# Mix loads on GpSimd's queue, three banks for the first mix, VectorE's products first, and empty budget behind each granule and block load

## The chip, the cores and the metric

One Trainium2 chip; the same program runs on its 8 cores, one batch element of 2048 tokens on each (plus 16 meta tokens). The time is the device time of the slowest core, in microseconds (us).

## The reference, cut to what matters

```python
u = rms_norm(h, pre_mix_g)              # h: 2064 x 1024
p = u @ w_in                            # 1024 -> 7168: glu (2048), q, k, v (3072), gates (2048)
gates = sigmoid(p[..., o4:] + gate_b);  g_conv, g_attn = split(gates)
y = depthwise_conv31(a * sigmoid(gate)) + dw_b
y_conv = silu(layer_norm(y)) @ w_conv_out
# attention, 16 heads of 64, blocks of 128 queries over all keys before them:
z = q @ k.T / 8;  r = reversed cumsum of softplus(z);  a = exp(z - r)
y_attn = (a @ v) @ w_attn_out
h = h + rms_norm((g_conv * y_conv + g_attn * y_attn) @ w_o)
u = rms_norm(h);  a, b = split(u @ w_ffn_in);  f = (silu(a) * b) @ w_ffn_out      # 1024 -> 2 x 2816 -> 1024
h = h + rms_norm(f)
```

## The kernel before, in words

Two parts follow each other: a plan (`make_plan`, the list `PLAN`) up to the end of the attention, and a tail (`tail_plan`, the list `TAIL`) of mix, output projection and FFN. Each engine walks the same list and runs the items that are its own, in order; so the list is at once the order of TensorE (PE), VectorE (DVE), ScalarE (ACT), GpSimd (POOL) and of the DMA queues of SyncE (SP), ScalarE and GpSimd.

**The plan.** The attention is 128 units (8 pairs of heads x 16 query blocks, the blocks rising in even pairs and falling in odd ones). A unit has block number i and 16 + 128 (i + 1) keys. Per unit: PE makes z in chunks (item Z, L1445 and L1449), ACT a sigmoid (`om`, L1080), DVE two running products over the keys (item SC, L1285) and two differences (item MU, L1294), SP two transposing DMAs (L871) into `aT`, and every second unit PE multiplies by v (item AV, L1465), ACT copies (YV, L1183) and stores the result to `ya_d` (YO, L1169). `om` and `aw` have three buffers.

All other work of this part is filler, laid between the chunks of the units: projections for the next pair, and one script of three stages, `conv_script` (glu and the convolution, L1509), `ln_script` (layer norm in 16 granules of 128 tokens) and `co_script` (32 products with w_conv_out and 32 gates). A granule of `ln_script` is: load `yg` (LL, POOL queue, L1003), copy and square on ACT (LC, LQ), sums on PE (piece `ls`, L1518), their evacuation on ACT (L1139), four small POOL operations (LP: L1042, L1044, L962, L964), two small DVE ones (LD: L1336, L1338), a broadcasting product on PE (piece `lb`, L1523), two DVE operations (E5: L1347, L1350), eight Silu pieces on ACT (LS, L1199) and a store. One and a half gate products go with each. `co_script` works on one block `ycs` of 512 tokens with a single buffer: after each fourth product the next block is loaded (CL, POOL queue, L1031).

`make_plan` gives each element of filler a cost (`elem_cost`: 0.88 for four matmuls, 1.0 for a GAP, which emits nothing). The sum of all costs is spread over the units 13 to 116 in proportion to their keys plus 40; so a GAP takes budget and leaves a stretch of attention without filler.

**The first mix.** `mx` jobs (eight products of `wat` with `yab`, block GO[0]) are filler in the units 121 to 125. All use PSUM bank 5: a new one first flushes what is pending, PE waits for the multiplication of the one before (L1267, out of PSUM) and DVE adds (L1274). After the last unit come the eight products of MX 1 (L1428), with the last two AV and YV between them. The operands are loaded on SP's queue: four blocks `yab` (L853) and 32 tiles `gtL` (L847, four buffers). SP therefore waits, between its transposes, for `ev6`, for `mix_done`, and for the store of the attention's results (`st_ya`) before the loads of the YV items 57, 59 and 61.

**The tail.** `MX` 2 and 3 with the first output projection and norm between them, then four groups g of 512 tokens: eleven steps D1 (FFN in; PE L1617 and L1621, ACT Silu L1249, DVE product L1396), four D2 (FFN out, L1634, then ACT square, POOL root, DVE L1405 and L1408, store L922). Between the D1 of group g stand the items of the next group's projection and norm: S (PE, L1593), P1 (ACT L1226, POOL, DVE L1375 and, with the residual `h` loaded on SP at L917, L1379), P2 (ACT L1234, POOL, DVE L1385) and P3 (PE transposes L1600, copy on ACT or DVE L1390). SP issues the weight slabs (L835), each behind a wait for the step that frees its buffer, the residual loads and the stores, in the order of `TAIL`.

## Time and profile before

| | us |
|---|---|
| median of 3 runs | 2035.77 (1938.71 to 2074.0) |
| the profiled execution | 1922.15 |
| its span, slowest core (core 2) | 1920.6 |
| its spans, all cores | 1897.3 to 1920.6 |

The stages stand in the trace of core 2 at about: norm 0 to 46 us, attention with projections and convolution to 640, with layer norm 640 to 940, with the convolution's output to 1180, the last units with the first mix to 1262, the remaining mix to 1353, FFN to the end. The pages' shares are of the span; "PEclk" is the clock that TensorE was granted, as a fraction of full speed, and the idle time in a row is that of the engine just before the instructions of the row, followed by what ended it.

### The profile page before, as it was taken

The page shows a single profiled execution, that of the slowest core. Times are in us where ns is not written, and L with a number is a line of the kernel's source. Part 1 is how long each engine was busy: PE and PEld are TensorE (multiplying, and loading weights), DVE is VectorE, ACT ScalarE, POOL GpSimd, SP SyncE. Part 2 cuts the span into 40 slices and gives each one's busy share as a digit, 9 for nine tenths or more (in the row PEclk, how much of TensorE's full clock was granted, in tenths as well). Part 3 has the DMA queues.
Part 4 walks back from the last instruction along what each step waited for, and adds up shares of the span by engine and source line. Part 5 has one row for each costly group of instructions (what it writes and reads, how often), then busy time and mean ns, then how long its engine had stood idle before and what let it go on. Part 6 is the DMA issues. An engine that isn't in the chain of part 4 may idle for free.

```text
span 1920.6 us, 29242 instructions; the slowest of 8 cores (1897.3 to 1920.6 us)
## 1 busy us (share of the span) xinstructions
PE 1527.0 (80%) x10472; PEld 711.3 (37%) x10472; DVE 1247.3 (65%) x913; ACT 741.2 (39%) x1189; POOL 257.5 (13%) x351
## 2 busy tenths in 40 slices
PE   3578996998987874476398686569899989989998
PEld 2334442443453432133234233223334434434443
DVE  3899996899997875778689699946322232232222
ACT  4644443444443467876554344102211121121110
POOL 3211000001001042533300100001110010010000
PEclk9789997999998997678699788777789999999999
DMA  7598989868959897958996968896775342352231
GB/s 164 102 131 102 148 128 133 113 108 113 165 103 141 154 151 131 179 115 151 159 167 141 149 158 188 205 280 201 205 210 142 143 175 97 137 183 99 99 110 44
DMA packets 483262, 279.51 MB, mean 146 GB/s; under 512 B 408736, under 2 KB 445728, under 8 KB 474672
## 3 DMA queue, kind: packets, MB, share of 16 engines
q1 hardware_dynamic: 347872, 192.15, 45.1%
q0 software_dynamic: 99024, 55.06, 21.6%
q10 hardware_dynamic: 36224, 30.42, 6.1%
q8 instruction: 88, 1.44, 0.3%
q14 instruction: 54, 0.44, 0.1%
...
## 4 chain that ended last, share of the span: by engine, by line
PE 53%; DMA 13%; DVE 12%; issue 10%; ACT 5%; SPq 4%; POOL 2%; ACTq 1%; DVEq 0%; POOLq 0%
PE pp L1570 13%; PE pp L1634 8%; PE pp L1617 8%; PE pp L1621 7%; DVE om L1285 5%; PE pp L1509 5%; DVE aw L1294 4%; SPq L871 3%; PE pp L1593 3%; PE pp L1445 3%; DMA aT<-aw 3%; DMA ycs<-ycs_d 2%; DMA h<-x 2%; PE pp L1465 2%; PE pp L1494 2%
## 5 line engine op out<-in xcount | busy, mean ns | idle before, releaser
L1285 DVE TENSOR_TENSOR_SCAN om<-om,ones 128x144 f32<-128x144 f32 (+15 forms) x256 | 618.2, 2445 | 67.9 <-ACT om L1080 67.5
L1080 ACT ACTIVATE om<-pp 128x832 f32<-128x832 f32 (+12 forms) x352 | 294.2, 840 | 465.6 <-PE pp L1445 253.8
L1294 DVE TENSOR_TENSOR aw<-om 128x144 bf16<-128x144 f32 (+15 forms) x256 | 321.3, 1296 | 25.1 <-DMA aT<-aw 25.1
L1396 DVE TENSOR_TENSOR hT<-pp,sl 128x512 bf16<-128x512 f32 x88 | 60.2, 690 | 247.8 <-PE pp L1621 231.2
L1617 PE MATMUL pp<-u2T,wsl 128*128 128x512 bf16 x704 | 180.7, 403 | 28.7 <-DVE hT L1396 24.6
L1621 PE MATMUL pp<-u2T,wsl 128*128 128x512 bf16 x704 | 174.6, 393 | 0.0
L1570 PE MATMUL pp<-uT,wq 128*128 128x512 bf16 (+1 forms) x576 | 139.8, 383 | 41.8 <-ACT uT L1089 14.4
L1249 ACT ACTIVATE sl<-pp 128x512 f32<-128x512 f32 x88 | 52.5, 597 | 278.7 <-PE pp L1617 275.9
L1634 PE MATMUL pp<-wfo,hT 128*128 128x512 bf16 x704 | 152.6, 379 | 4.2 <-DVE hT L1396 4.2
L1465 PE MATMUL pp<-aT,vp 128*64 128x256 bf16 (+1 forms) x1280 | 90.7, 295 | 76.6 <-DMA aT<-aw 76.3
L1570 PE MATMUL pp<-uT,wsl 128*128 128x512 bf16 (+1 forms) x640 | 134.4, 352 | 13.9 <-ACT ys L1146 5.4
L1509 PE MATMUL pp<-ubf,Dg 64*64 64x512 bf16 x1984 | 123.5, 388 | 23.2 <-ACT al L1115 9.8
L1445 PE MATMUL pp<-kp,qp 64*128 64x416 bf16 (+12 forms) x704 | 126.8, 361 | 17.7 <-ACT om L1080 17.5
L1617 PEld LDWEIGHTS pp<-u2T,wsl 128*128 128x128 bf16 x704 | 71.0, 102 | 120.0 <-issue 55.3
L962 POOL TENSOR_SCALAR st<-st 128x1 f32<-128x1 f32 x48 | 18.1, 378 | 683.4 <-ACT sqj L1226 314.6
L1465 PEld LDWEIGHTS pp<-aT,vp 128*64 128x64 bf16 x1280 | 71.2, 121 | 99.8 <-issue 97.4
L1405 DVE SCALAR_TENSOR_TENSOR tmpA<-pp,st,gbcC 128x1024 f32<-128x1024 f32 x16 | 20.5, 1284 | 132.4 <-POOL st L964 132.4
L1621 PEld LDWEIGHTS pp<-u2T,wsl 128*128 128x128 bf16 x704 | 71.2, 101 | 91.0 <-issue 22.8
L1634 PEld LDWEIGHTS pp<-wfo,hT 128*128 128x128 bf16 x704 | 68.6, 98 | 88.2 <-issue 6.1
L1570 PE MATMUL pp<-uT,gaw 128*128 128x512 bf16 x256 | 76.4, 444 | 30.7 <-ACT lst L1139 25.7
L1570 PE MATMUL pp<-ycs,wco 128*128 128x512 bf16 x256 | 71.0, 418 | 31.8 <-DMA ycs<-ycs_d 31.8
L1570 PEld LDWEIGHTS pp<-uT,wq 128*128 128x128 bf16 x576 | 49.8, 102 | 108.6 <-issue 69.9
...
## 6 DMA issues: line engine op xcount, KB each, us to landing
...
```

The costliest lines, as they stand in the source:

```text
L871: e.dma_start_transpose(out=aT[k % 2][:, 0:i + 2, h, cs:cs + 128], in_=aw[u % 3][:, h, b:E + 112]).then_inc(tr[u % 3], 16)
L1080: e.activation(out=om[s][:, :, b + off:b + off + w], in_=ppv(n % 2)[:, :, 0:w], func=AF.Sigmoid, scale=-0.125).then_inc(om_done, 1)
L1285: e.tensor_tensor_scan(out=keys, data0=keys, data1=ones1[:, 0:1].to_broadcast([128, n]), initial=1.0, op0=ALU.mult, op1=ALU.mult).then_inc ...
L1294: e.tensor_tensor(out=aw[u % 3][:, h, b:E], in0=om[u % 3][:, h, b + 1:E + 1], in1=om[u % 3][:, h, b:E], op=ALU.subtract).then_inc(mu_done, 1)
L1396: e.tensor_tensor(out=hT[:, hc, :], in0=bank(2 * fi + 1)[:, :], in1=sl[fi][:], op=ALU.mult).then_inc(f_dve, 1)
L1445: ins = e.matmul(ppv(n % 2)[:, h, 0:w], qp[p % 2][64 * h:64 * h + 64, 128 * i:128 * i + 128], kp[p % 2][64 * h:64 * h + 64, off:off + w], ...
L1465: ins = e.matmul(bank(4)[64 * h:64 * h + 64, c0:256], vp[p % 2][:, kb, 64 * h:64 * h + 64], aT[k % 2][:, kb, h, c0:256], start=kb == 0, st ...
L1509: ins = e.matmul(bank(6 + half)[64 * tb:64 * tb + 64, :], Dg[64 * half:64 * half + 64, j, :], ubf[c % 2][64 * half:64 * half + 64, t0:t0 + ...
L1570: ins = e.matmul(bank(bb)[:, :n], w[:, kc, ws], src[:, kc, us], start=kc == 0, stop=kc == KC - 1)
L1617: ins = e.matmul(bank(2 * fi)[:, :], wsl5[b][:, kc, fi * 128:(fi + 1) * 128], u2T[g % 2][:, kc, :], start=kc == 0, stop=kc == KC - 1)
L1621: ins = e.matmul(bank(2 * fi + 1)[:, :], wsl5[b][:, kc, 256 + fi * 128:256 + (fi + 1) * 128], u2T[g % 2][:, kc, :], start=kc == 0, stop=kc ...
L1634: ins = e.matmul(pp[pi][:, 512 * s:512 * s + 512], hT[:, hc, 128 * tt:128 * tt + 128], wfo[:, hc, 512 * s:512 * s + 512], start=hc == 0, s ...
```

## The change

It has six edits.

1. The loads of `yab` and the first 20 tiles `gtL` move from SP's queue to GpSimd's, at the same places of `PLAN` (new semaphores `ld_mp`; tiles 20 to 31 stay on SP in the tail, on `ld_mx`). GpSimd also takes over the waits in front of them.
2. `mx` jobs take the next of the three banks 5, 6 and 7 as the other filler does, and DVE's part of one is flushed after 400 keys of scanned work instead of when the next begins (1400 stays the threshold for `lb`).
3. A GAP (cost 1.0, no work) behind each of the 16 `ls` pieces.
4. Three GAPs instead of one behind each of the seven block loads CL 1 to 7.
5. `tail_plan`: no norm item in the first D1 step of a group, two in the next six, then one.
6. A second order of the tail, `VTAIL`, for DVE and SP: D2 of the last tile of groups 0 to 2 comes behind D1 step 0 of the next group.

```diff
@@ -146,7 +146,7 @@
         if b % 2:
             s += gate()
         if b < NG:
-            s += pieces_of(("ls", b))
+            s += pieces_of(("ls", b)) + [("GAP",)]
         if b == NG - 1:
             assert not gates
             s += [("GW", f) for f in range(3)]
@@ -177,7 +177,7 @@
         if 12 <= n < 16:
             s.append(("CW", n - 8))
         if n % 4 == 3 and n < 31:
-            s += [("CL", n // 4 + 1), ("GAP",)]
+            s += [("CL", n // 4 + 1), ("GAP",), ("GAP",), ("GAP",)]
         if n + 2 < 32:
             s += pieces_of(co_job(n + 2, "gc"))
             if 12 <= n + 2 < 16:
@@ -233,7 +233,7 @@
     def scanned(u):
 
         work[0] += nkeys(u)
-        while pend5 and work[0] - pend5[0][1] >= 1400:
+        while pend5 and work[0] - pend5[0][1] >= (1400 if pend5[0][0][0] == "lb" else 400):
             flush5()
         while pendg and work[0] - pendg[0][1] >= 1400:
             flushg()
@@ -274,11 +274,7 @@
             if job[0] in ("pq", "pk", "pv"):
                 while any(j[0] == "nt" for j in pend6):
                     flush6()
-            if job[0] == "mx":
-                while pend5:
-                    flush5()
-                use = [5]
-            elif job[0] == "lb":
+            if job[0] == "lb":
                 while pend5:
                     flush5()
                 while ("ls", job[1]) in pend6:
@@ -496,7 +492,7 @@
             plan.append(("D1", g, s, 0))
             if g == 0:
                 plan.append(("wfo", s, 0, 0))
-            take = 2 if s < 6 else 1
+            take = 0 if s == 0 else 2 if s < 7 else 1
             plan += nxt[:take]
             nxt = nxt[take:]
         for tt in range(4):
@@ -505,6 +501,14 @@
             nxt = nxt[1:]
         plan += nxt
     return plan
+
+
+def vector_order(tail):
+
+    order = [it for it in tail if not (it[0] == "D2" and it[1] < 3 and it[2] == 3)]
+    for g in range(3):
+        order.insert(order.index(("D1", g + 1, 0, 0)) + 1, ("D2", g, 3, 0))
+    return order
 
 
 def build_program():
@@ -753,7 +759,7 @@
                 use = [6, 7] if job[0] == "cv" else [bk[job]]
                 free_n[job] = [held[b] for b in use if b in held]
                 if job[0] == "mx":
-                    held[5] = (mx_rd, job[2] + 1)
+                    held[bk[job]] = (mx_rd, job[2] + 1)
                     continue
                 for b in use:
                     held[b] = (ev5 if by_dve else ev6, ev_n[job])
...
@@ -819,7 +817,7 @@
             return pe_n[it] if it[0] == "S" else pe_n[it + (1, 1)]
 
         def out_before(it):
-            stored = [j for j in TAIL[:TAIL.index(it)] if j[0] == "D2"]
+            stored = [j for j in VTAIL[:VTAIL.index(it)] if j[0] == "D2"]
             return [sum(1 for j in stored if j[2] % 2 == a) for a in range(2)]
 
         def stcol(kind, g, tt):
@@ -841,16 +839,8 @@
             e.dma_start(out=dwT[:], in_=dwT_d).then_inc(ld_par, 16)
 
             def mix_load(i):
-                j, f = i // 8, i % 8
-                if i >= 4:
-                    e.wait_ge(mix_done, i - 3)
-                e.dma_start(out=gtL[i % 4][:], in_=gt1_d[GO[j], :, f, :, :]).then_inc(ld_mx[i % 4], 16)
-
-            def ya_load(j):
-                if j >= 2:
-                    e.wait_ge(mx_mm, 8 * (j - 1))
-                src = ya_d[:, 512 * GO[j]:512 * GO[j] + 512].rearrange("(p d) n -> d p n", d=128)
-                e.dma_start(out=yab[j % 2][:], in_=src).then_inc(ld_ya[j % 2], 16)
+                e.wait_ge(mix_done, i - 3)
+                e.dma_start(out=gtL[i % 4][:], in_=gt1_d[GO[i // 8], :, i % 8, :, :]).then_inc(ld_mx[i % 4], 16)
 
             for it in PLAN:
                 if it[0] == "NL":
@@ -870,33 +860,14 @@
                     cs = 128 * (i % 2)
                     e.dma_start_transpose(out=aT[k % 2][:, 0:i + 2, h, cs:cs + 128],
                                           in_=aw[u % 3][:, h, b:E + 112]).then_inc(tr[u % 3], 16)
-                elif it[0] == "MX" or (it[0] == "E5" and it[1][0] == "mx"):
-                    mix_load(8 * it[1][1] + it[1][2] + 4 if it[0] == "E5" else 8 * it[1] + it[2] + 4)
                 elif it[0] == "TS":
                     _, g, f = it[1]
                     n = 16 * (f // 4) + 4 * g + f % 4
                     e.wait_ge(cp_done, n + 1)
                     e.dma_start(out=gt1_d[g, :, f, 1, :], in_=cob[n % 2][:]).then_inc(st_t1[n % 2], 16)
-                elif it[0] == "YV" and it[1] >= NU // 2 - 7 and it[1] % 2:
-                    j = (it[1] - (NU // 2 - 7)) // 2
-                    if j == 0:
-                        e.wait_ge(ev6, EV6)
-                        for r in range(2):
-                            e.wait_ge(st_sg[r], 16 * sg_stores[r])
-                            e.wait_ge(st_t1[r], 16 * 16)
-                    if j < 3:
-                        e.wait_ge(st_ya[0], 16 * (it[1] // 2 + 1))
-                        e.wait_ge(st_ya[1], 16 * (it[1] // 2 + 1))
-                        ya_load(j)
-                    if j == 0:
-                        for i in range(4):
-                            mix_load(i)
-            e.wait_ge(st_ya[0], 16 * 32)
-            e.wait_ge(st_ya[1], 16 * 32)
-            ya_load(3)
             e.wait_ge(mu_done, 2 * NU)
             ahead = slab_items[2:]
-            for it in TAIL:
+            for it in VTAIL:
                 kind, g, tt = it[0], it[1], it[2]
                 if kind == "MX" and 8 * g + tt + 4 < 32:
                     mix_load(8 * g + tt + 4)
@@ -962,6 +933,18 @@
                 e.tensor_scalar(out=tile, in0=src, scalar1=eps, scalar2=None, op0=ALU.add).then_inc(signal, 1)
                 e.wait_ge(signal, done + 1)
                 e.tensor_tensor(out=tile, in0=tile, in1=nhalf[:shape[0], 0:1].to_broadcast(shape), op=ALU.pow).then_inc(signal, 1)
+
+            def mix_load(i):
+                j, f = i // 8, i % 8
+                if i >= 4:
+                    e.wait_ge(mix_done, i - 3)
+                e.dma_start(out=gtL[i % 4][:], in_=gt1_d[GO[j], :, f, :, :]).then_inc(ld_mp[i % 4], 16)
+
+            def ya_load(j):
+                if j >= 2:
+                    e.wait_ge(mx_mm, 8 * (j - 1))
+                src = ya_d[:, 512 * GO[j]:512 * GO[j] + 512].rearrange("(p d) n -> d p n", d=128)
+                e.dma_start(out=yab[j % 2][:], in_=src).then_inc(ld_ya[j % 2], 16)
 
             for it in PLAN:
                 kind = it[0]
@@ -1049,6 +1032,25 @@
                     for hf in range(2):
                         e.dma_start(out=wat[:, 4 * hf:4 * hf + 4, :],
                                     in_=w_attn_out[512 * hf:512 * hf + 512, :].rearrange("(kc p) f -> p kc f", p=128)).then_inc(ld_wat, 16)
+                elif kind == "MX" or (kind == "E5" and it[1][0] == "mx"):
+                    mix_load(8 * it[1][1] + it[1][2] + 4 if kind == "E5" else 8 * it[1] + it[2] + 4)
+                elif kind == "YV" and it[1] >= NU // 2 - 7 and it[1] % 2:
+                    j = (it[1] - (NU // 2 - 7)) // 2
+                    if j == 0:
+                        e.wait_ge(ev6, EV6)
+                        for r in range(2):
+                            e.wait_ge(st_sg[r], 16 * sg_stores[r])
+                            e.wait_ge(st_t1[r], 16 * 16)
+                    if j < 3:
+                        e.wait_ge(st_ya[0], 16 * (it[1] // 2 + 1))
+                        e.wait_ge(st_ya[1], 16 * (it[1] // 2 + 1))
+                        ya_load(j)
+                    if j == 0:
+                        for i in range(4):
+                            mix_load(i)
+            e.wait_ge(st_ya[0], 16 * 32)
+            e.wait_ge(st_ya[1], 16 * 32)
+            ya_load(3)
             for it in TAIL:
                 if it[0] in ("P1", "P2", "D2"):
                     c = stcol(it[0], it[1], it[2])
@@ -1263,8 +1265,11 @@
 
             def mix_mul(i):
                 e.wait_ge(mx_mm, i + 1)
-                e.wait_ge(ld_mx[i % 4], 16 * (i // 4 + 1))
-                e.tensor_tensor(out=gtL[i % 4][:, 0, :], in0=bank(5 if i < 8 else i % 4)[:, :], in1=gtL[i % 4][:, 0, :],
+                if i < 20:
+                    e.wait_ge(ld_mp[i % 4], 16 * (i // 4 + 1))
+                else:
+                    e.wait_ge(ld_mx[i % 4], 16 * (i // 4 - 4))
+                e.tensor_tensor(out=gtL[i % 4][:, 0, :], in0=bank(bk["mx", 0, i] if i < 8 else i % 4)[:, :], in1=gtL[i % 4][:, 0, :],
                                 op=ALU.mult).then_inc(mx_rd, 1)
 
             def mix_add(i):
@@ -1355,7 +1360,7 @@
                     if i > 8:
                         mix_add(i - 1)
 
-            for it in TAIL:
+            for it in VTAIL:
                 kind, g, tt = it[0], it[1], it[2]
                 i = tt % 2
                 if kind == "MX":
```

The part left out counts the semaphore steps of DVE in the order `VTAIL` and those of the other engines in the order `TAIL`.

## Rows read from the trace of the kernel before

**Rows 1.** slowest core: us, mean granted clock

```profile
core 2: 1920.6 us, clock 0.888
```

**Rows 2.** stages of core 2: us, busy us of each engine, PEclk, DMA share, GB/s

```profile
46.00:640.00 594.00, 488.21 (x4799) 241.46 (x4797) 540.48 (x345) 265.70 (x426) 54.11 (x62) 0.91 0.88 123
640.00:940.00 300.00, 188.75 (x1476) 92.10 (x1474) 234.76 (x149) 209.64 (x334) 111.57 (x103) 0.81 0.86 149
940.00:1180.00 240.00, 188.89 (x1094) 80.97 (x1096) 185.91 (x121) 105.79 (x165) 18.15 (x24) 0.87 0.93 164
1180.00:1262.00 82.00, 40.45 (x270) 19.04 (x267) 78.13 (x65) 20.20 (x30) 0.00 (x0) 0.74 0.83 197
1262.00:1353.00 91.00, 74.78 (x303) 31.48 (x301) 45.88 (x65) 12.25 (x21) 8.46 (x16) 0.76 0.77 239
1353.00:1920.60 567.60, 529.85 (x2400) 236.17 (x2400) 148.48 (x163) 103.94 (x175) 47.26 (x91) 0.94 0.41 136
```

**Rows 3.** layer-norm stretch 640 to 940, waits: engine line waited for, us, times, longest

```profile
PE pp L1570 <- ACT lst L1139: 39.4, 9, 8.8
...
PE pp L1523 <- DVE dg L1338: 21.6, 7, 6.1
```

**Rows 4.** DVE groups of 680 to 857: shapes xcount, busy us, mean ns, idle before

```profile
L1285 DVE TENSOR_TENSOR_SCAN om<-om,ones 128x2064 f32<-128x2064 f32 x4 | 17.8, 4452 | 3.6 <-ACT om L1080 3.6
...
L1347 DVE TENSOR_TENSOR yg<-yg,pp 128x1024 f32<-128x1024 f32 x11 | 13.4, 1216 | 28.1 <-PE pp L1523 28.1
L1294 DVE TENSOR_TENSOR aw<-om 128x2064 bf16<-128x2064 f32 x4 | 9.0, 2302 | 0.0
```

**Rows 5.** source view of the block load L1031: who waited for it, landing time

```profile
L1031 POOL DMA_DIRECT2D ycs<-ycs_d x8: 528/542/560, 947.3 to 1158.8; - x8
...
  PE pp L1570: 31.8, 7
...
DMA to landing us min/median/max: 5.5/7.2/19.0
```

**Rows 6.** the chain that ended last, 1250 to 1292: start us, us, what

```profile
1263.56 11.95 DMA ya_d<-yas
...
1276.15 2.29 SPq L871
...
1282.56 5.11 DMA gtL<-gt_d
...
1288.60 3.41 PE pp L1428 x8
```

**Rows 7.** shorter stretches, same columns as rows 2

```profile
293.00:358.00 65.00, 49.73 (x452) 23.22 (x453) 45.27 (x53) 24.73 (x46) 4.38 (x5) 0.85 0.93 118
573.00:640.00 67.00, 47.64 (x482) 22.62 (x478) 50.19 (x54) 23.82 (x41) 7.06 (x8) 0.87 1.01 129
640.00:680.00 40.00, 36.30 (x314) 16.70 (x312) 30.50 (x16) 20.37 (x30) 4.43 (x5) 1.00 0.97 188
680.00:857.00 177.00, 100.93 (x718) 47.58 (x718) 127.97 (x77) 132.23 (x211) 71.26 (x68) 0.76 0.78 141
```

**Rows 8.** last units, 1180 to 1262, DVE groups with idle time before them

```profile
L1285 DVE TENSOR_TENSOR_SCAN om<-om,ones 128x1552 f32<-128x1552 f32 (+11 forms) x24 | 45.3, 1912 | 2.2 <-ACT om L1080 2.2
```

**Rows 9.** source view of the mix loads L847

```profile
DMA to landing us min/median/max: 3.7/5.3/9.7
```

**Rows 10.** source view of the small POOL operation L1042: count, ns min/median/max

```profile
L1042 POOL TENSOR_TENSOR lst<-lst x16: 183/1854/4067, 694.2 to 914.6; 128x1 f32<-128x1 f32 x16
```

**Rows 11.** timeline at a group boundary, PE and DVE: start us, us, instructions

```profile
1510.07 1.28 DVE L1405 SCALAR_TENSOR_TENSOR tmpA<-pp,st,gbcC 128x1024 f32<-128x1024 f32 x1 [6.90 <-POOL st L964]
...
1514.28 7.07 PE L1593 MATMUL pp<-wsl,mixT 128*128 128x512 bf16 x32
```

**Rows 12.** timeline of PE in the tail: start us, us, instructions, [idle before <- releaser]

```profile
1583.46 3.57 PE L1617 MATMUL pp<-u2T,wsl 128*128 128x512 bf16 x8 [5.90 <-DVE hT L1396]
...
1615.70 38.15 PE L1634 MATMUL pp<-wfo,hT 128*128 128x512 bf16 x176 [1.06 <-DVE hT L1396]
```

28 lines of the change are left out of this document (11 added, 17 removed).

## The prediction, made before the kernel was built

> **What bounds the kernel now.** I read the view of the cores first: core 2 is the longest, and it has the detailed trace [rows 1]. Then a table of busy time by stage [rows 2], because the shares of the whole span mix stages with different limits. From 46 to 640 us DVE works 540 of 594 us and TensorE 488: the running products bound it, with little to win. From 640 to 940 (layer norm) DVE works 235 of 300 us and TensorE 189: nobody is full, 65 us of DVE are idle. From 940 to 1180 (the convolution's output) it is 186 of 240, so 54 us idle, with TensorE at 189. From 1180 to 1262 DVE is full again (78 of 82). From 1262 to 1353 TensorE works 75 of 91 us, and from 1353 on it is 530 of 568. DVE's scans and differences are the same work in either kernel, so up to 1180 the change can only win DVE's idle time.
>
> Next the waits. In the layer-norm stretch TensorE stood 39.4 us for the evacuation of the sums on ACT and 21.6 us for the small DVE operations [rows 3], that is, for links of the granule's chain, and DVE stood 28.1 us for the broadcasting product that ends it [rows 4]. In the output stretch TensorE stood 31.8 us in 7 waits for block loads [rows 5]. At the seam behind the attention the chain of waits [rows 6] reads: store of the attention's result 11.95 us, then four transposes on SP 6.3 us (1276.15 to 1282.5), then the load of a mix tile 5.11 us, then the first product at 1288.60.
>
> **Edit 3, a GAP behind each granule's sums.** By the plan's own costs the filler is 248.3 (convolution) + 107.3 (layer norm) + 119.6 (output) + 174.0 (projections) = 649.3 over the units 13 to 116. With 16 + 14 GAPs it is 679.3, so every unit gets 4.6% more budget. A granule costs 0.9 + 0.5 + 0.6 + 1.0 + 1.5 x 1.76 = 5.64, then 6.64. Per unit there are 1.046 x 5.64 / 6.64 = 0.89 times as many granules as before, and layer norm starts near unit 70 instead of 74 and ends near 90 instead of 94. The stretch 680 to 857 holds 11 granules (11 operations at L1347) and 8 of the longest units (four groups of four scans, with 2064, 1936, 1808 and 1680 keys, and one scan more; the longest unit is 2 x 4.45 + 2 x 2.30 = 13.5 us of DVE) [rows 4]. That is 177 / 11 = 16.1 us per granule with DVE idle 177 - 128 = 49 us [rows 7], 4.5 us for each. If a granule's chain has a fixed length and the added attention only fills it, the stretch shrinks to 9.8 granules, 158 us, a gain of 19; the 1.2 granules that go elsewhere bring back DVE work of 1.2 x 3.1 = 3.8 us (two operations of 1.22 and two small ones), so 16. If each granule costs its idle time anyway, only the idle time of the displaced ones can go, 1.2 x 4.5 = 5 us; and nothing is gained if it reappears with them. I take 13, nearer the fixed chain, since both of TensorE's waits are for ACT and DVE queues that move on during a chunk of attention. Ends: 0 and 20.
>
> **Edit 4, three GAPs behind a block load.** Two more units of cost are 2 / 11.4 of a longest unit (2104 x 0.00543 = 11.4), 0.175 x 13.5 = 2.4 us of attention between load and use. Seven loads give 17 us at most, within the 31.8 us of waiting and the 54 us of idle DVE [rows 2, 5]. The loads land in 5.5 to 19.0 us, so few waits go entirely. Some of the wait is hidden by scans already, since DVE is idle for 54 us with other causes too; I take 10. Ends: 0 and 17.
>
> **The price of both.** The convolution's 248.3 is to be done by unit 70, where it now stands at 233: 15 more in earlier units, of which 0.88 is four matmuls. 32 matmuls take 7.07 us in the tail [rows 11], so four take 0.88 us, and the 15 are about 15 us of TensorE. Beside it DVE is full in most of 46 to 640, which hides it; it shows where the short units make TensorE and ACT the limit: 293 to 358 (DVE 45 of 65) and 573 to 640 (50 of 67) [rows 7]. These are a fifth of the stretch, and hold less than their share of filler. I take 5. Ends: 0 (all under DVE) and 30 (all uncovered, and at half the clock).
>
> **Edit 2, three banks.** TensorE no longer stands for DVE's multiplication in units 121 to 125. But DVE does the same 8 multiplications and 8 additions and is idle in this stretch for only 82 - 78.1 = 3.9 us, 2.2 of them for ACT [rows 2, 8]. At most 3.9 us, and I take 2, of one sum with the next edit.
>
> **Edit 1, loads on GpSimd's queue.** What goes from SP: four `yab`, 20 `gtL` loads, and the waits for `ev6`, `mix_done` and the store. What was queued behind them: the transposes, and so AV and the store itself. At the seam SP waits for the store until 1275.5 and only then issues four transposes, although the last unit's DVE work ended near 1262, and behind these the tile loads. After the change the transposes leave at once, and GpSimd has the tile loads directly behind the wait: 6.3 us less in the chain [rows 6]. The store's 11.95 us stay; it shares its moment with two weight slabs and four residual tiles on ACT's queue. An issue on GpSimd costs 0.54 us as for `ycs` [rows 5], and two stand in the way; with this I take 5. Ends: 0 (the store lands later by as much) and 8 (SP's earlier transposes also bring the store forward). GpSimd is idle from 1180 to 1262 [rows 2], so nothing waits behind it there; its first roots come with the norm of the first mix, after the waits for the last store.
>
> The tile loads land in 3.7 to 9.7 us from SP [rows 9]. In the attention each is issued four products ahead, so some us more stay hidden. The small operation L1042 takes 0.18 us or up to 4.07 [rows 10]: it is held while DVE scans. The Trainium skill, DMA: Bandwidth & Descriptors, "SWDGE vs HWDGE vs iDMA", says that GpSimd writes its descriptors into SBUF, in the state from which VectorE can lock it out, and that loads of SP and ACT are immune to it. By that rule the moved loads land later while DVE works; by the rows they don't hold the path. The block loads on the same queue took 5.5 us at best and 19.0 at worst [rows 5], so this is a rival below.
>
> **Edits 5 and 6, the tail.** At a group boundary DVE did D2 of the last tile (from 1510.07) ahead of the products, but the next TensorE instruction started at 1514.28 with no idle time before it [rows 11]. So the products were late and no one waited: the new order is worth 0. Moving S one step back keeps its distance to P1 and the stall of 5.90 us at 1583.46 [rows 12], which comes from the residual load that SP issues behind a slab's wait; one such stall stands in each half of a group, and all six stay. Won: the last P3 now lies between the last D1 and D2, and covers part of the 1.06 us for which D2 waits [rows 12], in three groups: 2 us. Ends: 0 and 3.
>
> **Sum.** -13 - 10 + 5 - 2 - 5 - 2 = -27. Against the profiled execution, 1922 us (span 1920.6), that gives 1895. The runs shown have their median 2035.77 at 5.9% above that execution, and go from 0.9% to 7.9% above it; 1895 is in the terms of the profiled execution, and I give the range for runs.
>
> **Rivals.**
> A. The gaps only displace idle time: what layer norm and the block loads lose comes back with the displaced granules. For it: nine of TensorE's waits are for ACT's queue, which stays as long [rows 3]. -27 + 23 = -4: 1918.
> B. The gaps fill more: half of the 119 us of idle DVE between 640 and 1180, 60, with the other terms -4: 1858 at the end, 1872 in its middle. For it: TensorE stalls in order, and each stall also holds the scores. Against: the waits found come to 39.4 + 21.6 + 31.8 = 93 us of TensorE, part of which DVE's scans hide, and the GAPs end none of them whole [rows 3, 5].
> C. TensorE becomes the bound in the denser convolution: 20 us instead of 5: 1910. For it: 488 of 594. Against: DVE's 540.
> D, the other side. The looser filler lowers TensorE's granted clock in 940 to 1180. It is 0.87 there, with TensorE busy 189 of 240; it was 1.00 in 640 to 680 where TensorE was busy 36 of 40 us, and 0.76 where it was busy 101 of 177 [rows 7]. At 0.76 the 189 us become 216, 27 more, and edit 4 wins nothing: -27 + 10 + 27 = +10: 1932. It decides from where TensorE's busy time passes DVE's 186, which is at once.
> E. The moved loads land late by a scan (1.9 us in the mean here [rows 8]) in each of eight products, and DVE waits: +15: 1910.
>
> **How the numbers follow.** Forecast 0.37, own range 1882 to 1908; A 0.18, B 0.20, C 0.10, D 0.10, E 0.05. A difference under about 2% can hardly be told from none here. 2% below 1922 is 1884: B, and a quarter of the forecast, 0.29. 2% above is 1961, which only an extreme of D reaches: 0.04. Within 2%: 0.67. In the terms of the profiled execution 1864 to 1932 holds 8 in 10. The runs of before lie up to 7.9% above theirs and their median 5.9%, which no term of mine removes; the upper end takes this in, 1922 x 0.986 x 1.059 = 2007, with 28 for A and D: 2035.
>
> **What would show it.** Step by step: granules per long unit 1.2 instead of 1.4 and less DVE idle time from the first `yg` load to the last; TensorE's wait for `ycs` below 20 us; the stretch before layer norm longer by some us at equal units; transposes right behind their differences on SP, with the first product of MX 2 some 21 us behind the last unit where it is 27 now; TensorE's stalls of 4 to 6 us in the tail, six of them, unchanged. Wrong it is if the granted clock between 940 and 1180 falls, if DVE waits for mix tiles within the attention, or if the idle time of the layer norm is only found elsewhere.

## The result and the profile after

The changed kernel is slower: 1955.89 us median (1941.25 to 2064.26) against 1930.02 us (1918.19 to 2100.28) of the kernel before beside it on the same chip, ratio 1.0143, 95% interval [1.0121, 1.0165]. Its profiled execution took 1950.37 us. Some executions of either kernel run at a lower granted clock on one die or both and take some per cent longer; the ratios here and below leave them out. The core with the detailed trace:

```profile
core 5: 1948.8 us, clock 0.893
```

Against [rows 1], 1920.6 us at 0.888, the span grew by 28 us at about the same clock. To see where, I cut both kernels at equal work and not at equal times: at the first scan of the units 12, 16, 72, 100, 120 and 127, and at the first output projection S. The stretches of after, core 5 (us; busy us and count of PE, PEld, DVE, ACT, POOL; PEclk, DMA share, GB/s):

```profile
129.00:192.30 63.30, 45.68 (x388) 23.97 (x385) 52.58 (x24) 24.71 (x42) 8.86 (x12) 0.87 0.73 95
192.30:666.00 473.70, 406.03 (x4156) 195.65 (x4153) 409.89 (x267) 199.41 (x322) 34.10 (x39) 0.94 0.90 127
666.00:1011.80 345.80, 216.08 (x1497) 106.56 (x1496) 254.63 (x180) 225.68 (x363) 130.46 (x106) 0.79 0.91 145
1011.80:1243.90 232.10, 170.74 (x1062) 76.57 (x1061) 205.02 (x110) 99.53 (x150) 16.61 (x23) 0.87 0.91 172
1243.90:1285.40 41.50, 26.94 (x154) 11.95 (x153) 40.67 (x46) 7.66 (x12) 5.15 (x9) 0.83 1.00 204
1285.40:1331.60 46.20, 21.21 (x84) 8.63 (x83) 10.75 (x20) 1.16 (x3) 4.08 (x7) 0.68 0.97 214
```

The same cuts in the kernel before, core 2 (they are not those of [rows 2]):

```profile
128.20:180.60 52.40, 46.96 (x388) 25.64 (x388) 52.40 (x24) 24.56 (x43) 5.27 (x6) 0.93 0.84 114
180.60:635.10 454.50, 385.46 (x3992) 188.03 (x3990) 408.82 (x267) 194.95 (x315) 30.78 (x35) 0.95 0.93 128
635.10:975.30 340.20, 212.55 (x1617) 102.83 (x1618) 255.07 (x178) 226.19 (x366) 115.62 (x108) 0.80 0.90 151
975.30:1216.50 241.20, 184.31 (x1108) 80.55 (x1106) 206.98 (x111) 103.84 (x156) 14.09 (x19) 0.87 0.85 168
1216.50:1261.30 44.80, 23.96 (x140) 10.20 (x140) 40.95 (x45) 6.72 (x11) 0.00 (x0) 0.77 0.82 185
1261.30:1291.80 30.50, 21.89 (x88) 8.83 (x89) 9.27 (x17) 1.15 (x3) 0.00 (x0) 0.71 1.04 298
```

Row by row the change is +10.9, +19.2, +5.6, -9.1, -3.3 and +15.7 us. So 30 us go in the units 12 to 72, ahead of both kinds of GAP. In units 16 to 72 DVE does the same work (409.89 for 408.82) and TensorE 20.6 us more. What stopped DVE's scans in units 16 to 72, after and then before (engine line waited for: us, times, longest):

```profile
DVE om L1290 <- ACT om L1082: 44.3, 26, 4.1
```

```profile
DVE om L1285 <- ACT om L1080: 21.1, 13, 3.5
```

Twice as many scans wait for a sigmoid, 23 us more, against a loss of 19.2. The sigmoid waits for z, and z stands in TensorE's queue behind the filler; the sigmoids' own wait for z, on two lines, after and then before, grew by 18.8 us in all:

```profile
ACT om L1082 <- PE pp L1450: 128.6, 76, 4.0
ACT om L1082 <- PE pp L1454: 107.8, 51, 8.7
```

```profile
ACT om L1080 <- PE pp L1445: 123.3, 75, 9.2
ACT om L1080 <- PE pp L1449: 94.3, 49, 12.6
```

The units 12 to 16 have a cause of their own. TensorE waits for a weight load, after (waits):

```profile
PE pp L1575 <- DMA wsl<-w_in: 16.4, 1, 16.4
```

and on GpSimd's timeline:

```profile
151.35 2.63 POOL L903 DMA_DIRECT2D wq<-w_in  x3 [39.12 <-PE pp L1499]
...
154.00 0.91 POOL L970 DMA_DIRECT2D wsl<-w_in  x1
```

The first weights of the convolution (item WL) leave at 154.00, behind the loads of `wq` that wait 39 us for TensorE's last product of a value projection (L1499). In the kernel before (source view of the same load) they had left at 111.5, ahead of that wait:

```profile
L987 POOL DMA_DIRECT2D wsl<-w_in x8: 878/902/933, 111.5 to 467.8; - x8
```

With 4.6% more budget the projections of pair 1 end before the script starts, and the `wq` loads of pair 2, which wait for their end, get ahead of WL in the plan.

In the layer norm (units 72 to 100) some of the waits that the GAP was for shrank, and others grew by more. After:

```profile
DVE om L1290 <- ACT om L1082: 74.4, 18, 17.7
DVE yg L1352 <- PE pp L1528: 13.9, 6, 5.9
...
PE pp L1528 <- DVE dg L1343: 28.0, 7, 13.1
...
PE pp L1499 <- ACT lst L1141: 10.6, 2, 5.3
PE pp L1575 <- ACT lst L1141: 8.7, 5, 5.9
```

Before, in the same units, the two DVE rows and beside them [rows 3]:

```profile
DVE om L1285 <- ACT om L1080: 40.3, 15, 7.5
...
DVE yg L1347 <- PE pp L1523: 30.5, 10, 11.2
```

TensorE's 39.4 us for the evacuated sums became 19.3 and DVE's wait for the broadcast 13.9. But TensorE's wait for DVE's small operations, the other link of the chain, grew from 21.6 to 28.0 us, and the scans now wait 74.4 us. From the first `yg` load to the last, DVE is idle for 69.4 us in the mean of the cores, and was for 54.9. Behind the block loads the time waited did not fall (31.8 in 7 before [rows 5]), and the landing is about the same; the other wait of this stretch, DVE for ACT's `cob`, fell from 31.7 us in 11 to 26.4 in 5:

```profile
  PE pp L1575: 37.1, 7
...
DMA to landing us min/median/max: 5.7/7.7/16.2
```

At the seam (source view of SP's transposes, after, from the last scan to S):

```profile
L861 SPq DMA_TRANSPOSE aT<-aw x6: 1162/3598/7063, 1283.3 to 1305.1; - x6
...
DMA to landing us min/median/max: 21.0/23.7/25.9
```

and before:

```profile
L871 SPq DMA_TRANSPOSE aT<-aw x5: 1167/1188/2292, 1259.9 to 1281.3; - x5
...
DMA to landing us min/median/max: 3.9/5.0/8.0
```

The chain that ended last, after, in this place:

```profile
1284.75 7.06 SPq L861
...
1305.14 21.02 DMA aT<-aw
...
1326.51 0.76 PE pp L1470 x6
```

SP no longer waits for the store, as forecast. But a transpose now takes up to 7.06 us to issue and 21 to 26 us to land, and the last attention product waits for it, where the last product of the chain in [rows 6] waited for a mix tile. This core has the longest seam of the eight. Over all of them the last transpose leaves 11 to 21 us behind the start of the last scan (before: 18 to 26), and the last six land in 11.2 us in the median (before: 6.8). The last units have no idle scan any more, as the 2.2 us of [rows 8] are gone:

```profile
L1290 DVE TENSOR_TENSOR_SCAN om<-om,ones 128x1552 f32<-128x1552 f32 (+10 forms) x22 | 44.0, 2041 | 0.0
```

In the tail the six stalls of TensorE behind `hT` are still there (24.6 us before), each behind a wait of DVE for the residual load, and D2's wait fell from 4.2 to 2.9 us in all, the two idle times that [rows 12] shows one example each of:

```profile
L1622 PE MATMUL pp<-u2T,wsl 128*128 128x512 bf16 x704 | 177.6, 398 | 35.6 <-DVE hT L1401 29.2 <-DVE u2T L1395 6.4
...
L1639 PE MATMUL pp<-wfo,hT 128*128 128x512 bf16 x704 | 152.6, 379 | 2.9 <-DVE hT L1401 2.9
```

**The scale for the experiments.** One core is a small sample, so the cuts were taken on all 8 cores of each kernel's trace. Each number is the mean of the cores in us, worked out from the start times of the scans, of the first S, the first D1 and the last D2. Units 12 to 16 and most of DVE's other stretches repeat to 0.1 us where the order is the same; 72 to 120 repeat to some 3 us, and the seam to 2.

| kernel | ratio, 95% | 12-16 | 16-72 | 72-100 | 100-120 | 120-127 | last scan to S | S to D1 | D1 to last D2 |
|---|---|---|---|---|---|---|---|---|---|
| before | | 52.4 | 454.6 | 342.2 | 238.1 | 42.7 | 31.7 | 58.4 | 555.3 |
| after | 1.0143 [1.0121, 1.0165] | 64.1 | 471.6 | 342.9 | 232.8 | 41.5 | 35.6 | 59.1 | 549.2 |
| no GAPs | 1.0010 [0.9979, 1.0042] | 52.4 | 456.1 | 342.2 | 237.2 | 41.8 | 33.7 | 58.8 | 552.2 |
| weights first | 1.0103 [1.0058, 1.0148] | 52.5 | 478.6 | 345.9 | 232.4 | 42.0 | 33.2 | 58.6 | 548.9 |
| edit 3 alone | 1.0041 [1.0006, 1.0076] | 52.4 | 470.1 | 322.2 | 254.8 | 42.7 | 31.2 | 58.4 | 551.8 |
| edit 4 alone | 1.0017 [0.9992, 1.0041] | 52.4 | 465.2 | 348.4 | 228.0 | 42.9 | 32.0 | 58.7 | 554.2 |
| GAPs, old density | 1.0017 [0.9994, 1.0040] | 52.4 | 456.9 | 341.4 | 247.6 | 42.0 | 33.0 | 58.0 | 550.1 |
| the same, edit 3 only | 1.0021 [0.9991, 1.0050] | 52.4 | 458.4 | 334.0 | 249.9 | 41.5 | 33.1 | 59.0 | 550.8 |
| dense, no GAPs | 1.0177 [1.0133, 1.0221] | 67.9 | 474.6 | 347.6 | 236.0 | 42.4 | 31.4 | 58.7 | 551.2 |
| dense, weights first | 1.0110 [1.0056, 1.0163] | 52.5 | 474.9 | 350.5 | 231.0 | 42.5 | 31.4 | 58.8 | 551.5 |
| thin | 1.0056 [1.0030, 1.0083] | 62.0 | 441.1 | 348.9 | 255.1 | 42.5 | 31.1 | 58.5 | 550.7 |
| edits 5 and 6 alone | 0.9987 [0.9965, 1.0010] | 52.4 | 455.1 | 341.9 | 240.3 | 42.5 | 31.2 | 58.4 | 549.4 |
| slabs behind last store | 1.0007 [0.9984, 1.0030] | 52.4 | 455.3 | 343.6 | 237.2 | 41.5 | 37.5 | 57.9 | 550.0 |
| slabs in unit 122 | 1.0012 [0.9980, 1.0044] | 52.4 | 457.4 | 344.3 | 240.3 | 60.0 | 21.4 | 59.0 | 550.8 |
| all held | 0.9976 [0.9945, 1.0006] | 52.4 | 457.1 | 343.6 | 238.8 | 41.5 | 24.6 | 68.1 | 549.6 |
| slabs 118, 120 | 0.9983 [0.9952, 1.0013] | 52.4 | 457.5 | 344.8 | 236.0 | 49.6 | 23.9 | 58.2 | 548.6 |
| and tiles held | 0.9939 [0.9907, 0.9970] | 52.4 | 456.6 | 341.5 | 239.6 | 49.6 | 20.1 | 58.8 | 549.8 |
| before, moved loads | 0.9927 [0.9892, 0.9963] | 52.4 | 454.8 | 344.4 | 239.5 | 42.6 | 18.6 | 58.8 | 550.9 |
| and edits 5, 6 | 0.9905 [0.9876, 0.9934] | 52.4 | 456.7 | 341.9 | 235.9 | 42.7 | 18.7 | 60.3 | 549.2 |
| and edit 2 | 0.9911 [0.9880, 0.9942] | 52.4 | 457.0 | 342.2 | 239.1 | 41.6 | 16.5 | 58.3 | 549.4 |

### The profile page after: what moved, and what is told of

It reads as the page before. It is cut to its first block, busy times and chain, and to the rows that moved or that the text cites. A ratio compares the mean times of both kernels' runs of the same rounds, so it can differ in the third digit from the quotient of the medians.

```text
span 1948.8 us, 29242 instructions; the slowest of 8 cores (1915.8 to 1948.8 us)
## 1 busy us (share of the span) xinstructions
PE 1518.7 (78%) x10472; PEld 714.0 (37%) x10472; DVE 1245.7 (64%) x913; ACT 742.3 (38%) x1189; POOL 289.5 (15%) x375
## 3 DMA queue, kind: packets, MB, share of 16 engines
q1 hardware_dynamic: 340832, 177.47, 42.9%
q0 software_dynamic: 102992, 69.74, 23.7%
## 4 chain that ended last, share of the span: by engine, by line
PE 52%; DMA 15%; DVE 10%; issue 10%; ACT 6%; SPq 4%; POOL 2%; ACTq 1%; DVEq 0%; POOLq 0%
PE pp L1575 13%; PE pp L1639 8%; PE pp L1622 7%; PE pp L1626 7%; PE pp L1514 5%; DVE om L1290 5%; SPq L861 4%; DMA aT<-aw 4%; PE pp L1598 3%; PE pp L1450 3%; DVE aw L1299 3%; DMA ycs<-ycs_d 2%; DMA h<-x 2%; PE pp L1470 2%; DMA yg<-y_d 2%
## 5 line engine op out<-in xcount | busy, mean ns | idle before, releaser
L1401 DVE TENSOR_TENSOR hT<-pp,sl 128x512 bf16<-128x512 f32 x88 | 60.3, 691 | 258.6 <-PE pp L1626 227.9
L1622 PE MATMUL pp<-u2T,wsl 128*128 128x512 bf16 x704 | 177.6, 398 | 35.6 <-DVE hT L1401 29.2
L1626 PE MATMUL pp<-u2T,wsl 128*128 128x512 bf16 x704 | 167.7, 381 | 0.0
L1470 PE MATMUL pp<-aT,vp 128*64 128x256 bf16 (+1 forms) x1280 | 96.4, 308 | 79.4 <-DMA aT<-aw 79.0
L1514 PE MATMUL pp<-ubf,Dg 64*64 64x512 bf16 x1984 | 127.3, 396 | 23.9 <-ACT al L1117 9.0
L1470 PEld LDWEIGHTS pp<-aT,vp 128*64 128x64 bf16 x1280 | 75.2, 126 | 102.6 <-issue 99.8
```

Source lines behind the costliest of these rows:

```text
L1401: e.tensor_tensor(out=hT[:, hc, :], in0=bank(2 * fi + 1)[:, :], in1=sl[fi][:], op=ALU.mult).then_inc(f_dve, 1)
L1470: ins = e.matmul(bank(4)[64 * h:64 * h + 64, c0:256], vp[p % 2][:, kb, 64 * h:64 * h + 64], aT[k % 2][:, kb, h, c0:256], start=kb == 0, st ...
L1514: ins = e.matmul(bank(6 + half)[64 * tb:64 * tb + 64, :], Dg[64 * half:64 * half + 64, j, :], ubf[c % 2][64 * half:64 * half + 64, t0:t0 + ...
L1622: ins = e.matmul(bank(2 * fi)[:, :], wsl5[b][:, kc, fi * 128:(fi + 1) * 128], u2T[g % 2][:, kc, :], start=kc == 0, stop=kc == KC - 1)
L1626: ins = e.matmul(bank(2 * fi + 1)[:, :], wsl5[b][:, kc, 256 + fi * 128:256 + (fi + 1) * 128], u2T[g % 2][:, kc, :], start=kc == 0, stop=kc ...
```

## The experiments: where the units 12 to 72 lose

**No GAPs** (after without edits 3 and 4).

```diff
-            s += pieces_of(("ls", b)) + [("GAP",)]
+            s += pieces_of(("ls", b))
-            s += [("CL", n // 4 + 1), ("GAP",), ("GAP",), ("GAP",)]
+            s += [("CL", n // 4 + 1), ("GAP",)]
```

> The changed kernel without its added GAPs (edits 3 and 4 undone; the moved loads, the banks and the tail stay). Theory Q (the loss comes from the GAPs' budget, mostly from two weight loads that fall behind another wait on GpSimd's queue near unit 15): 0.995 to 1.002 of the kernel before, since the traces give the tail 6 us less and the seam behind the attention 4 us more. Theory D (denser convolution filler, whatever the order): the same. Theory S (the loss is at the seam and in the moved loads): still 1.010 or more.

The ratio is 1.0010, as theories Q and D have it: everything of the loss that can be measured belongs to edits 3 and 4, and units 16 to 72 are back within 1.5 us.

**Edit 3 alone and edit 4 alone**, each on the kernel before.

> The kernel before with edit 3 alone: a GAP behind each of the 16 granules' sums. Its budget is 2.5% denser, and the two weight loads keep their place. Theory Q: 0.995 to 1.003. Theory D: 1.005 to 1.010, half of the whole. Theory S: 1.000. The recorded forecast had -13 us here, 0.995.

> The kernel before with edit 4 alone: three GAPs behind each of the seven block loads, 14 units of budget, 2.2% denser, the two weight loads in place. Theory Q: 0.993 to 1.002, with TensorE's wait for ycs down from 32 to some 20 us. Theory D: 1.005 to 1.010. Theory S: 1.000.

Edit 3 alone (1.0041) lies between the theories, edit 4 alone (1.0017) in Q's range. Neither moves units 12 to 16 (52.4); together they add 11.7, so that part is a threshold: in both plans WL still stands ahead of the `wq` load of unit 15. Units 16 to 72 grow by 15.5 and 10.6. With half of the added budget the scans' wait for the sigmoid grows by only 5 to 6 us; DVE also waits 8.7 and 4.1 us more for ScalarE's evacuation of the glu products (`al`). So the added work reaches DVE by more than one wait. Edit 3 really takes 20 us out of the layer norm, more than forecast, and 16.7 come back in 100 to 120. Edit 4 takes 10.1 from 100 to 120, as forecast, and 6.2 come back in 72 to 100. But TensorE's wait for `ycs`, for which it was made, fell only from 31.8 to 28.8 us (slowest cores) and not to some 20.

**Weights first** (after, with the first two weight loads ahead of everything in unit 13).

```diff
-    s = [("WL", 0), ("WL", 1), ("DG", 0)]
+    s = [("DG", 0)]
+    fill[13][:0] = [("WL", 0), ("WL", 1)]
```

> The whole change, with the first two weight loads of the convolution put at the start of unit 13, so that they stand ahead of the projection weights' load on GpSimd's queue as in the kernel before. Theory Q: TensorE's 16 us wait for wsl goes, units 12 to 20 take 105 to 110 us instead of 123, and the kernel is at 1.002 to 1.008 of the one before. Theory D: the time stays at 1.012 to 1.016 since the filler is as dense. Theory S: no difference to the changed kernel.

Units 12 to 16 return to 52.5, so the late load is their whole loss; 16 to 72 do not, and take 7 us more than in after. The ratio of 1.0103 lies between the two theories and leaves a second cause.

**GAPs with the old density**: the added GAPs stay, but the budget up to the end of the convolution is that of the kernel before; the rest is spread anew over what is left. The second kernel does so with edit 3 only.

```diff
-    rate = todo / sum(weight[first:last])
+    n_later = len(ln_script() + co_script())
+    gaps = sum(1.0 for el in script if el[0] == "GAP") - 10
+    rate = (todo - gaps) / sum(weight[first:last])
...
+        if gaps and len(script) <= n_later:
+            left = sum(elem_cost(el) for el in script + proj)
+            rate, gaps = (left + cum - lim) / sum(weight[s:last]), 0
```

> The whole change, but the budget of the units up to the end of the convolution is worked out without the added GAPs, and the GAPs are spread over what is left from layer norm on. So the units 12 to 72 get the filler of the kernel before, in its order. Theory D (denser filler in the convolution and at the start of layer norm costs the time): units 12 to 72 as before (447 us to the last scan of unit 72, not 474), and the kernel at 0.990 to 1.000. Theory P (the GAPs themselves cost, since layer norm and output only pass their idle time on): 1.003 to 1.010.

> As e5_split_rate with the GAPs behind granules alone (one GAP behind a block load, as before). Units 76 to 84 took 174 us in the kernel before and 140 us with these GAPs alone. Theory D: that gain stays, nothing is lost ahead of it, part of it comes back in units 100 to 112, where the output stage is compressed: 0.985 to 0.997. Theory P: 1.000 or more, because units 84 to 112 take back the whole.

Units 12 to 72 are back (509.3 and 510.8 for 507.0) and the ratio falls from 1.0143 to 1.0017 and 1.0021, short of what theory D promised. But 72 to 120 take 589.0 and 583.9 us for 580.3 before: the same GAPs at the old start of the layer norm win nothing over the two stages. Edit 3 now takes only 8.2 us out of the layer norm (334.0), and 11.8 come back behind it, so a part of the 20 us above came with the earlier start.

**Dense, no GAPs**: the reverse, on the kernel before (30 units of cost more up to the end of the convolution, taken back afterwards). **Dense, weights first** is the same with the two weight loads first, **thin** has 30 units fewer. The 447 for units 12 to 72 in these texts, and in the first of the two above, lacks the 59.5 us of the units 20 to 28; the number is 507.0.

```diff
-    rate = todo / sum(weight[first:last])
+    n_later, extra = len(ln_script() + co_script()), 30.0
+    rate = (todo + extra) / sum(weight[first:last])
...
+        if extra and len(script) <= n_later:
+            left = sum(elem_cost(el) for el in script + proj)
+            rate, extra = (left + cum - lim) / sum(weight[s:last]), 0
```

> The kernel before, all its elements and its two short GAP sets unchanged; only the budget of the convolution is raised by 30 units of cost (4.6%), and taken back from the later stages. No GAP is added. Theory (the density of the filler in units 12 to 72 is the loss): units 12 to 72 take 470 to 476 us of the mean core instead of 447, the wait for wsl in units 12 to 16 is there, layer norm starts early, and the later stages win a part of it back since their filler is thinner: ratio 1.007 to 1.015. Rival (it takes the GAPs in the layer norm beside the density, since they lengthen the order between waits): units 12 to 72 as in the theory, but with the whole gain of thinner later stages, ratio 1.000 to 1.003. Rival two (the loss is from the GAPs themselves and not from density): 12 to 72 stays within 5 us of 447.

> The dense convolution without any added GAP, and the two weight loads of the convolution put first, at the start of unit 13. Theory (of the 35 us that density added in units 12 to 72, the part in units 12 to 16 is the order of GpSimd's queue, the rest TensorE's stream): units 12 to 16 back to 52.4 to 53, units 16 to 72 still 15 to 22 us over the 455 of before, ratio 1.008 to 1.014. Rival (the late wsl load sets off all of it): units 16 to 72 within 5 us of 455, ratio under 1.005.

> The counterpart of the dense one: the kernel before with the budget of the convolution lowered by 30 units of cost (4.6%), given to the later stages. Theory (density in units 12 to 72 costs because it brings TensorE's stream to its limit): units 12 to 72 fall by 5 to 15 us from 447, since some idle time of DVE is left there, layer norm starts near unit 78 and the later, denser stages lose 10 to 30 us: ratio 1.000 to 1.010. Rival (the order of the kernel before is a lucky one, and any move of the filler against the attention costs): units 12 to 72 not under 447. A ratio under 0.998 would mean that the density before was itself too high.

Density without a single added GAP costs at least as much as the change: 1.0177, with 35.5 us in units 12 to 72, more than the 23 to 29 us and the 1.015 expected. With the weights first 15.1 of them go, and 20.4 stay. The wait of the scans tells dense from not dense in each kernel. The slowest core's row for units 16 to 72, in the order dense, dense with weights first, GAPs at the old density, thin:

```profile
DVE om L1289 <- ACT om L1084: 48.3, 27, 3.8
```

```profile
DVE om L1290 <- ACT om L1085: 51.7, 27, 5.9
```

```profile
DVE om L1295 <- ACT om L1087: 22.2, 14, 3.6
```

```profile
DVE om L1289 <- ACT om L1084: 18.5, 13, 2.4
```

Thin wins 13.5 us in units 16 to 72, 3.2 of them DVE work that left the stretch. It loses 9.6 in 12 to 16 by the same mechanism from the other side (GpSimd waits 45.4 us before a `wq` load, TensorE 18.8 us for `wsl`) and 23.7 in 72 to 120. So 30 units of cost are worth 20 us upward and 13.5 downward there, and thin pays 24 in the later stages. Both shifts that were tried cost; how much of thin's 1.0056 is the late load alone was not run. One number holds over all eleven kernels of this section, before and after among them: units 16 to 72 last 68 to 74 us longer than TensorE is busy in them (mean of the cores), from 441.1 us with 372.0 of TensorE (thin) to 478.6 with 407.2 (weights first).

## The experiments: the seam behind the attention

**Slabs behind the last store but two** (no GAPs; ScalarE's two weight slabs and gain vectors go from the last z to MX 1, the residual tiles to the sixth product of MX 1).

> The changed kernel without its added GAPs, with the two weight slabs (2 MB) and two gain vectors on ACT's queue behind the last transposes' issue (at MX 1, 0) and the four residual tiles at MX 1, 5. Theory K (the moved loads let SP's last transposes run into these 4 MB, and the seam loses what it should win): the last transposes land within 8 us instead of 17 to 21, the first product of S comes 24 to 28 us after the last scan instead of 34, and the kernel is at 0.995 to 0.999. Theory N (the seam is set by something else, as the wait for the attention's store): 32 us and no difference to 1.001.

The seam takes 37.5 us instead of 33.7, which neither theory has: K asked for 24 to 28, N for 32. Now the slabs leave in the very microseconds of the last transposes: these land in up to 23.7 us, and DVE itself waits 18.5 us for one (slowest core). The store lands in 2.6 us here and in 14.3 in after, and the seam is longer all the same. That pointed at the collision of slabs and transposes itself.

**Slabs in unit 122** and **all held**, both on the kernel without GAPs. The second, in the ScalarE block:

```diff
-                if kind == "Z" and it[1] == NU - 1 and it[2] == len(chunks(NU - 1)) - 1:
+                if kind == "MX" and it[2] == 3:
                     e.wait_ge(cast_f, 16 * 24)
+                    e.wait_ge(tr[(NU - 1) % 3], 32 * ((NU - 1) // 3 + 1))
```

> The changed kernel without edits 3 and 4, and ScalarE's two weight slabs and two gain vectors are issued five units earlier (in unit 122), its four residual tiles behind the sixth product of MX 1. Theory (at the seam the transposes lose time to 4 MB of ordinary loads in flight): the last transposes land in 3 to 9 us, from the last scan to the first S 24 to 29 us in the mean of the cores instead of 33.7, ratio against before 0.996 to 0.999. Rival (the seam is set by the store of the attention's result and the operand loads behind it, whatever else is in flight): 31 to 35 us, ratio 1.000 to 1.002. The price looked for: DVE waits in units 122 to 127 for late transposes, under 3 us.

> The changed kernel without edits 3 and 4, and all of ScalarE's seam loads (two weight slabs, two gain vectors, four residual tiles, 4 MB) wait until the last unit's transposes have landed. Theory (collision): the transposes land in 3 to 9 us; the slabs and residual tiles then land some 15 us later, beside the store, the operand block and the mix tiles, so the store may take as long as before (12 us or more): scan to first S 27 to 32 us, ratio 0.997 to 1.001. Rival (the store and operand loads set it): 31 to 35 us although the transposes are short. Transposes that still take over 15 us would refute the collision with ScalarE's loads outright.

From the last scan to S: 21.4 and 24.6 us instead of 33.7. The transposes at the seam with all 4 MB held:

```profile
L861 SPq DMA_TRANSPOSE aT<-aw x8: 1162/1188/2104, 1267.5 to 1278.4; - x8
...
DMA to landing us min/median/max: 2.3/5.7/14.0
```

Over all cores the last transpose now leaves 4 to 7 us behind the start of the last scan, and the last six land in 5.0 and 5.5 us in the median for the 10.0 of the kernel without GAPs. So the collision is shown. The ratios are 1.0012 and 0.9976, the first above the 0.996 to 0.999 expected, as both kernels pay elsewhere, and more than I had thought: the first 18.2 us in units 120 to 127 (TensorE waits 23 to 31 us for transposes there, by core, where it waited 8 to 13: the collision has only moved ahead of the last scan; I had allowed 3), the second 9.3 us between S and D1, where DVE waits 10.3 us for mix tiles beside the late slabs (core 1) and TensorE 10.7 us for the first norm.

**Slabs in units 118 and 120**, without and with the residual tiles held until the last transposes have landed.

```diff
+                if kind == "Z" and it[1] in (NU - 10, NU - 8) and it[2] == len(chunks(it[1])) - 1:
+                    r = (it[1] - NU + 10) // 2
...
+                    slab_load(e, slab_items[r])
```

> The changed kernel without edits 3 and 4; ScalarE's two weight slabs are issued in units 118 and 120, each with one gain vector, the four residual tiles where they were (behind the last sigmoid). Theory (each bulk load costs what it delays, so it must stand where three buffers of differences cover it): units 116 to 127 stay within 4 us of the 78 us that they take now (in the earlier try with both slabs in unit 122 they took 17 more), scan to first S 24 to 29 us, since 2 MB of residual tiles still collide, ratio 0.996 to 0.999. Rival (2 MB of residual tiles are as bad as 4): 31 to 34 us, ratio 1.000.

> As the one with slabs in units 118 and 120, and the four residual tiles wait until the last transposes have landed. Theory: the seam is free of bulk loads until then: scan to first S 20 to 24 us; first S to first D1 60 to 64 us where it was 68 with all 4 MB held and 58.8 without; ratio 0.992 to 0.996. Rival (the residual tiles alone delay the mix tiles as the 4 MB did): S to D1 68 us, ratio 0.998 or more.

23.9 and 20.1 us, and S to D1 at its old 58: the slabs are 10 us of the seam and the residual tiles 4. Units 120 to 127 still pay 7.8 (I had allowed 4).

**Before, moved loads**: the same move in the kernel before, with nothing of the change.

> The kernel before with nothing of the change, and ScalarE's slabs in units 118 and 120, its residual tiles held until the last transposes have landed. Theory (in the kernel before SP's own wait for the store holds the transposes back, so bulk loads are no collision there, but the store no longer shares with them): the store lands 4 to 8 us sooner, scan to first S 26 to 29 us instead of 31.7, ratio 0.996 to 1.000. Rival (edit 1 has no worth once the loads are moved): scan to S as in the version with GpSimd's loads, 20 to 24 us.

The best so far, 0.9927: 18.6 us, and nothing paid in 120 to 127. Both texts missed: 26 to 29 and 20 to 24 us, and 0.996 to 1.000. The expectation had the kernel before gain only by a quicker store, and held that it had no collision. The store did get quicker, 5.0 us where it took 11.95 [rows 6]. But in the kernel before, the two transposes that left beside the slabs, ahead of SP's wait for the store, landed in 4.5 to 19.4 us, by core, and here in 3.7 to 7.1. The next one left 12 to 21 us behind the start of the last scan there, and 3 to 6 here. After, then this kernel, the issues at the seam with their median landing:

```profile
ya_d<-yas ACTq DMA_DIRECT2D x3, 64.0 KB, 14.3
aT<-aw SPq DMA_TRANSPOSE x5, 24.1
```

```profile
ya_d<-yas ACTq DMA_DIRECT2D x3, 64.0 KB, 5.0
aT<-aw SPq DMA_TRANSPOSE x5, 5.3
```

Edit 1 alone can be read from two rows of the table. "And tiles held" and the last one, "and edit 2", have the loads of ScalarE at the same places and the edits 2, 5 and 6; only the first has edit 1. With it the units 120 to 127 take 49.6 us instead of 41.6 and the seam 20.1 instead of 16.5. The ratios, 0.9939 and 0.9911, have intervals that overlap. One place of the 8 us: in these units TensorE waits for transposes, with GpSimd's loads 26.7 to 31.9 us, by core, and with SP's 10.0 to 15.4 (core 1, then core 7):

```profile
PE pp L1471 <- DMA aT<-aw: 27.3, 3, 19.2
```

```profile
PE pp L1463 <- DMA aT<-aw: 13.4, 3, 10.0
```

Without edit 2 (before, moved loads) it is 2.2 to 5.3 us, as TensorE stands for DVE's multiplications instead, and the units take 42.6 us. On SP a mix load is issued between two pairs of transposes; on two queues both can be issued at any time. That this order is what saves the 8 us is my reading, and no run changed it alone.

## The experiments: the small edits

**Edits 5 and 6 alone**, and then the version to keep: before, moved loads, with edits 5 and 6, and with edit 2 as well.

> The kernel before with edits 5 and 6 alone (no norm item in the first FFN step, D2 of the last tile behind the next group's first products on DVE and SP). The recorded forecast had 2 us: 0.999. If the traces' difference from the first FFN step to the last D2, 549 to 552 us against 552 to 555, is real, it is 3 to 6 us: 0.997 to 0.998. If it belongs to the clock of single cores: 1.000.

> The kernel before with ScalarE's slabs in units 118 and 120 and its residual tiles held until the last transposes have landed, and with edits 5 and 6. Theory: edits 5 and 6 are worth 2 us between the first D1 and the last D2 (mean over the runs so far with them 550, without them 552), so the ratio against before is 0.991 to 0.993, and 1 us under the same kernel without them. Rival (they are worth the 6 us seen between the two kernels of the study): ratio 0.989 to 0.990, D1 to D2 545.

> As the other kernel of this call, with edit 2 (three banks, early flush) as well; all loads of the mix stay on SP. Theory: units 120 to 127 fall from 42.6 to 41 or 41.5 us as edit 2 did beside edit 1, ratio 0.990 to 0.993, not to be told from the other by its ratio alone. Rival (with SP's loads the banks only move the wait to the tile loads): 42.6, no difference.

From D1 to the last D2 the 7 kernels without edits 5 and 6 have 552.2 us in the mean (550.7 to 555.3) and the 13 with them 549.8 (548.6 to 552.2): 2.4 us, and the forecast was 2. Single kernels of the two groups overlap, and alone the edits' ratio, 0.9987, can't be told from 1. The two kernels of the study show 6 only because its first member is the highest of all. Edit 2 takes 120 to 127 from 42.7 to 41.6 with the loads on SP; on GpSimd's queue, where it was never run apart from edit 1, it is 41.5. The two last kernels can't be told from each other (0.9905 and 0.9911), nor surely from the one without the small edits (0.9927); both beat the kernel before by 0.9%, and by the two ratios (1.0143 / 0.991) the change by 2.3%.

## Why the prediction was wrong

Forecast: 1895, with -27 us. Measured: ratio 1.0143, some +27 on 1922; the mean core +21.9 and the slowest more, since its seam is 10 us longer than the mean.

- **The price of both (edits 3 and 4), +5: the step that failed.** It is +28.7 (units 12 to 72). It fell in two places. The argument that DVE is full in most of the stretch and hides 15 us of TensorE is not how these two engines meet: DVE was idle for 46 of the 454.5 us and TensorE for 69, and each us of added TensorE work (20.6) lengthened the stretch by about one (19.2), because a scan starts when z is through TensorE's queue. In every kernel of the first group of runs the length of this stretch was TensorE's busy time and 68 to 74 us. My upper end of 30 was nearly reached, but not by what I had put into it: the clock in 16 to 72 was 0.94 where it had been 0.95, and in units 12 to 16 the change moved work past a queue that I had not followed: 11.7 us from a weight load behind a waiting `wq` load on GpSimd. I had asked for each moved step what it is moved past, but took the added budget for a change of amounts and not of order.
- **Edits 3 and 4, -13 and -10.** Together -4.6 in 72 to 120. The single runs give -20 and -10 in the stages they were put in, the sizes that I had forecast or more, but partly by luck: at the old density edit 3 takes only 8.2 us out, and the wait that edit 4 was for fell by 3 us. What was wrong was to take them as gains of the whole: each displaces the other stage's filler, and +16.7 and +6.2 come back there. That is rival A (gaps only displace idle time), which had 0.18; of its reasons ACT's queue shows: scans waiting for sigmoids rose from 40.3 to 74.4 us. At the old density, where the two effects can be seen without the price, the GAPs are worth nothing (1.0017 against 1.0010). My sign for them failed too: DVE's idle time from the first `yg` load to the last rose from 54.9 to 69.4 us, and the eight longest units hold 11 granules as before, 1.4 per unit and not 1.2.
- **Edit 1, -5.** The seam is +3.9 in the mean of the two kernels, and +2.3 over all with the slabs in the old place (33.7 in five with the edit, 31.4 in seven without). SP's wait went, as the step "the transposes leave at once" has it, but each issue was slow; the conclusion "6.3 us less in the chain" did not hold, for I had named the 4 MB of slabs and residual tiles as company of the store alone and not of the transposes. SP's wait for the store had kept the last four transposes behind the bulk loads. Rival E (tile loads late within the attention, 0.05) was not seen.
- **Edit 2, -2:** -1.2. **Edits 5 and 6, -2:** -2.4 over all kernels, and the six stalls stayed as said.
- **Rival C** (TensorE's bound, 1910) had the right mechanism and a chance of 0.10, with 20 us; by the runs it was 17 in 16 to 72, and 11.7 besides from the queue. **B** would have needed its GAPs to end waits in both stages. **D** did not happen: 0.87 in 100 to 120 in both kernels.
- The plan did shift as forecast: layer norm starts at unit 71 and not 74. With all five terms at their measured values, 28.7 - 4.6 + 3.9 - 1.2 - 6.1, the sum is +20.7, and the mean core had +21.9.

The range up to 2035 held the time only through what I had added for the runs' spread. In the terms of the profiled execution, 1864 to 1932, 1950 is outside. The +0 to +30 of the price was known, and its upper end alone turns -27 into -2; no rival joined it with a seam that loses.
